# Moving the first two weight roundings inside the first norm of a two-block transformer kernel

## The edit

In the first norm alone, the rounding of chunk 0 is called behind the sixth square of X (d == 5) and no longer behind the exponential that ends `RIN`. The rounding of chunk 1 is called behind the fifth block of A (d == 4) and no longer behind the eighth. Nothing is added or left out.

```diff
                 act.activation(SQ[:, d % 2], X[:, d], ACT.Square).then_inc(*sq.up(s, d))
+                if first and d == 5:
+                    feed()
             act.wait_ge(*sq_sum(s, DB - 1))
             act.activation(RIN[:, :], PS[:, 0], ACT.Ln, bias=EPSC[:, 0:1], scale=1.0 / D).then_inc(*rms_ln.up(s))
             act.wait_ge(*rms_ln(s))
             act.activation(RIN[:, :], RIN[:, :], ACT.Exp, scale=-0.5).then_inc(*rin_x.up(s))
-            if first:
-                feed()
             for d in range(DB):
                 act.wait_ge(*scaled(s, d))
                 act.activation(AHI[:, d], T[:, d % 3], ACT.Identity, bias=0.0 if shift is None else shift[:, d:d + 1]) \
                     .then_inc(*a_hi.up(s, d))
-            if first:
-                feed()
+                if first and d == 4:
+                    feed()
```

## The computation

```python
mod = (jax.nn.silu(c) @ w_mod[l] + b_mod[l]).reshape(B, N_MOD, D_MODEL)
sh1, sc1, gt1, ... = [mod[:, j, None, :] for j in range(N_MOD)]
h = rms_norm(x, g_pre_ffn1[l]) * (1 + sc1) + sh1
x = x + 0.5 * gt1 * rms_norm(swiglu(h, w_gate1[l], w_up1[l], w_down1[l]), g_post_ffn1[l])
...  # a mixer of two attention branches, a second feed-forward part, then the second block
```

## Baseline

| what | value |
|---|---|
| time, median of 3 (lowest to highest) | 3119.48 us (3117.08 to 3122.48) |
| profiled execution: its own time / its span | 3117.67 us / 3116.2 us |
| busy: PE, ACT, DVE, POOL | 95%, 34%, 36%, 40% of the span |
| mean granted TensorE clock | 0.973 |
| chunk 0: its transfer is issued | 9.05 us |
| weight transfers issued in the first 80 us: issue to landing, min / median / max | 4.7 / 17.6 / 26.6 us |
| PE's waits from 36 us to 400 us, all that the view lists | 8.4 and 0.3 us for the low part of chunks, 1.7 and 0.3 us for `MOD` |

### Its profile

One profiled execution on the slowest core, in us unless ns is written; L12 is line 12 of the kernel. 1 busy time (PEld: TensorE's weight loads), 2 busy tenths in 40 slices (PEclk: granted clock), 3 DMA queues, 4 the chain that ended last, 5 costly groups with the idle time before them and its releaser, 6 DMA issues.

```text
span 3116.2 us, 32530 instructions
## 1 busy us (share of the span) xinstructions
PE 2958.5 (95%) x13406; PEld 2365.7 (76%) x13406; DVE 1127.6 (36%) x1951; ACT 1054.7 (34%) x1360; POOL 1242.0 (40%) x932
## 2 busy tenths in 40 slices
PE   7999988999999999989999889999989989899998
PEld 5888866766787788867888668878868867778886
DVE  7344025974224211014220256666641141242201
ACT  3222134344344322233322335445432243332221
POOL 2454532332225344544444324434424435444442
PEclk9999998899999999999999999999999989999999
DMA  6555222111112122222222212112112313212221
GB/s 246 194 205 196 83 79 74 55 55 62 54 55 95 68 95 100 103 81 81 95 95 95 81 65 82 68 68 81 68 54 95 110 66 105 85 68 95 97 104 69
DMA packets 41701, 290.45 MB, mean 93 GB/s; under 512 B 4561, under 2 KB 6865, under 8 KB 9426
## 3 DMA queue, kind: packets, MB, share of 16 engines
q1 hardware_dynamic: 36320, 257.17, 23.3%
q10 hardware_dynamic: 5234, 31.20, 2.5%
HBM read 286.26 MB, written 2.10 MB: 93 GB/s over the span
## 4 chain that ended last, share of the span: by engine, by line
PE 88%; DVE 6%; ACT 3%; DMA 1%; POOL 1%; issue 1%; ACTq 0%; SPq 0%; DVEq 0%
PE PS L208 25%; PE PS L210 24%; PE PS L209 24%; PE PS L1678 2%; DVE TR L355 1%; ACT WHI L181 1%; PE PS L452 1%; PE PS L1695 1%; PE PS L1468 1%; POOL WLO L194 1%; PE PS L2262 1%; DVE X L360 1%; PE PS L1694 1%; PE PS L396 1%; DVE SSQ L343 1%
## 5 line engine op out<-in xcount | busy, mean ns | idle before, releaser
L194 POOL TENSOR_TENSOR WLO<-RAW,WHI 128x512 fp32r<-128x512 f32 x928 | 1241.8, 1369 | 1837.1 <-ACT WHI L181 1836.9
L208 PE MATMUL PS<-AHI,WHI 128*128 128x512 f32 x2376 | 960.2, 404 | 47.9 <-DVE ALO L364 18.5
L210 PE MATMUL PS<-AHI,WLO 128*128 128x512 f32 x2376 | 934.9, 393 | 0.0
L209 PE MATMUL PS<-ALO,WHI 128*128 128x512 f32 x2376 | 934.8, 393 | 0.0
L181 ACT ACTIVATE WHI<-RAW 128x2048 fp32r<-128x2048 f32 x232 | 443.6, 1912 | 530.6 <-DMA RAW<-in_weights 506.8
L208 PEld LDWEIGHTS PS<-AHI,WHI 128*128 128x128 f32 x2376 | 452.3, 190 | 159.9 <-issue 48.5
L209 PEld LDWEIGHTS PS<-ALO,WHI 128*128 128x128 f32 x2376 | 452.3, 190 | 96.6 <-issue 6.9
L210 PEld LDWEIGHTS PS<-AHI,WLO 128*128 128x128 f32 x2376 | 451.5, 190 | 96.6
L208 PE MATMUL PS<-HHI,WHI 128*128 128x512 f32 x704 | 274.8, 390 | 0.3 <-DVE MOD L460 0.3
L210 PE MATMUL PS<-HHI,WLO 128*128 128x512 f32 x704 | 274.9, 390 | 0.0
L209 PE MATMUL PS<-HLO,WHI 128*128 128x512 f32 x704 | 274.7, 390 | 0.0
(11 more groups left out here) (390 smaller groups left out, 3362.2 us busy)
## 6 DMA issues: line engine op xcount, KB each, us to landing
RAW<-in_weights SPq DMA_DIRECT2D x232, 1024.0 KB, 4.8
MW<-in_w_mod ACTq DMA_DIRECT2D x10, 2560.0 KB, 9.5
MWF<-in_w_mod SPq DMA_DIRECT2D x8, 1024.0 KB, 15.2
MW<-in_w_mod SPq DMA_DIRECT2D x1, 2560.0 KB, 29.3
X<-in_xT SPq DMA_DIRECT2D x1, 2048.0 KB, 14.2
out_xT<-X ACTq DMA_DIRECT2D x8, 256.0 KB, 2.0
MEMT<-in_memT ACTq DMA_DIRECT2D x1, 1024.0 KB, 5.5
MASKB<-in_consts ACTq DMA_DIRECT2D x1, 576.0 KB, 3.9
```

The lines of the kernel that those rows point to most:

```text
L194: m = pool.tensor_tensor(WLO[:, n % SLOTS, cols], RAW[:, n % SLOTS, cols], WHI[:, n % SLOTS, cols].bitcast(F32), ALU.subtract)
L208: pe.matmul(out, WHI[:, slot, cols], hi, start=first, stop=False)
L209: pe.matmul(out, WHI[:, slot, cols], lo, start=False, stop=False)
L210: return pe.matmul(out, WLO[:, slot, cols], hi, start=False, stop=last)
```

## Expected

The prediction took the start to be bound by the low parts of the first two chunks; the up product starts 4.4 us earlier, nearly all reaching the end: 3119.5 - 4.3 = 3115.2 us, range 3110 to 3120 us.

## Measured

The edit hardly moved the run time (-0.2%).

| | before | after |
|---|---|---|
| time, median (lowest to highest of 15) | 3119.48 us (3117.05 to 3122.48) | 3111.14 us (3106.93 to 3122.01) |
| ratio after / before, 95% interval | | 0.998 (0.9972 to 0.9988) |
| profiled execution: its own time / its span | 3117.67 / 3116.2 us | 3111.06 / 3109.6 us |
| mean granted TensorE clock | 0.973 | 0.974 |

The account below looks back on a forecast made before the run.

Parts of the forecast that it names:

- The mechanism: Start: rounding chunk 0 early starts TensorE at 41.8 us instead of 46.7; chunk 1 early starts the up product 4.4 us earlier.
- That the norm slips by 0.3 us at most: First norm: rounding chunk 0 behind the sixth square falls into ScalarE's idle time, 1.57 us ahead of the seventh square.
- The last low block at 54.4 us and the up product at 56.2 us: Blocks 5 to 7 share time with GpSimd, about 1.7 us an instruction; the up product starts at 56.2, not 60.6 us.
- That nearly all of it reaches the end: Behind the up product's start TensorE hardly waits, so of 4.4 us earlier some 4.3 us reach the end.
- The time, 3115.2 us: Whole kernel: 3119.5 - 4.3 us; chances 0.22 faster by over 0.2%, 0.74 within 0.2%, 0.04 slower.
- The rival, that pieces of work for blocks 5 to 7 let TensorE fall back to its lower clock: Gate product: 30 more matmuls at 0.43 us against 0.23 cost 6 us, giving 3121 us; slower had chance 0.04.

## Afterwards

### Why the prediction was nearly right, and where its terms were off

The cause of the gain is the earlier start of the first two products. Before, TensorE sat idle for 8.36 us until GpSimd had the low part of chunk 0; after, it waits 3.18 us for VectorE's first block. The up product then began 23.5 us behind the start of the norm's root (`RIN`), when GpSimd had chunk 1; now it begins 19.3 us behind it, when VectorE has the last low block of A. So everything behind comes 4.2 us earlier, in both traces of the changed kernel. With both moves kept and TensorE's start put back by six extra VectorE instructions, the kernel took 3119.84 us beside 3119.39 us of the kernel before (ratio 0.9999, interval 0.9990 to 1.0008): no other effect of the change is seen, though one of up to 3 us would still fit the interval.

- **The mechanism: right.** The prediction said that rounding chunk 0 early lets the gate product start when the first low block of A is there (41.8 us; measured 42.6 us), and that rounding chunk 1 early takes away the wait ahead of the up product. With chunk 0 alone moved the kernel took 3116.01 us (ratio 0.9988) and TensorE waited 1.43 us for chunk 1; with chunk 1 alone, 3117.74 us (0.9995, the interval holds 1) and the 8.37 us of idle time were back. By their traces the moves are worth an estimated 3.1 us and, as the clock stood in that trace, 1.1 us.
- **That the norm slips by 0.3 us at most: mis-sized.** It looked at ScalarE alone, whose rounding did not make the root later at all. The cost came through VectorE: beside GpSimd its instructions for the eighth product of scale and shift took 1.38 us and not 0.50 us, and the first block started 0.74 us later behind the root. The prediction saw this sharing for blocks 5 to 7 and left it out where chunk 0 had moved to. With TensorE kept busy ahead of the norm, so that the norm is faster, the same cost grew and left 1.3 of the 4.2 us.
- **The last low block at 54.4 us and the up product at 56.2 us: 1.0 and 0.6 us too early.** Measured were 55.4 and 56.8 us. Of the 1.0 us, 0.7 us is the term above and 0.3 us the root, which began that much later in this run. The 0.6 us owes something to luck: 54.4 us and six matmuls of 0.23 us are 55.8 us and not 56.2 us, and this slip of 0.4 us took back a part of the miss.
- **That nearly all of it reaches the end: right.** From there on the traces run in parallel but for stretches at the lower clock, and none of the 4.2 us is lost.
- **The time, 3115.2 us: 4.1 us above the median of 3111.14 us, inside the range.** The forecast gain was 4.3 us; the ratio gives 6.2 us (3.7 to 8.7) and, measured again, 4.7 us (1.9 to 7.5). The 4.2 us of the start lie in both intervals. The best chance, 0.74, was given to a change within 0.2%, and the ratio of 0.998 lies on that border.
- **What the forecast has no term for: the lower clock behind the start.** From the small sums right behind the up product to the end, the kernel before needs 3042.1 us and the two traces of the changed kernel 3039.4 and 3038.8 us, 2.7 and 3.3 us less. In the first trace this gain lies near 320 us and between 380 and 575 us, in the second nearly all of it near 2,530 and 2,560 us, so it does not come from one place that the change acts on. That speaks for chance. It isn't settled: the changed kernel with TensorE kept busy ahead of the norm gains at the same two places as the second trace, all three kernels with both moves and an early start have 1.9 us or more less to the end than the other five, and no experiment held the clock fixed.
- **The rival, that pieces of work for blocks 5 to 7 let TensorE fall back to its lower clock: did not happen.** In the first trace of the changed kernel it stayed at 1.2 GHz for 6.1 us of the gate product, up to 48.7 us (before, 5.2 us), and did not fall back. That cost nothing, as the last low block at 55.4 us set the end; waits for the last two blocks cost some 0.4 us.

### What to carry to other kernels

Ask of work on a side engine not only whether the engine that issues it has room, but which engine runs beside what it sets off: here ScalarE's gap was free, and the price was paid by VectorE next to GpSimd. Ask also what ends last once the wait is gone: here it was the low part of chunk 1 before and the last block of VectorE after. Trace each term of a start-up to a common instruction (here the norm's root) before comparing two traces; the runs' own starts differ by more than the change. When a gain of 4 us stands in a kernel whose executions spread over 6 us or more, an experiment that puts only the suspected start back, read by its trace and not by its median alone, says more than another median of the same kernel.

### What the runs showed of the hardware that was not expected

- TensorE's clock in the first 40 us is not the same in each run of the same program. Up to the root, the kernel with chunk 1 alone moved is the kernel before, yet its clock rose at 39.5 us and not at 28.1 us, and its root began 5.7 us later. The rise of the changed kernel came at 28.2 us in one trace and at 33.1 us in the other, and its root began at 37.5 and 39.8 us. Until it rose, four sums took 3.76 us, and 1.96 us behind it. The Trainium skill says in "TensorE: Matmul & The Clock Gate", "Part 1", that the same kernel can show another number of matmuls at the lower clock from run to run; these traces agree.
- The profile shows a granted clock of 1.00 from 20 to 28 us, ahead of the first rise, although four sums of squares took 3.76 us there and 1.96 us behind it. Ahead of the first rise, only the lengths of the matmuls tell the level.
- Four matmuls whose results are not used, put where TensorE would wait at 17 to 22 us, made the kernel before faster by 3.8 us (3115.01 us beside 3118.83 us; ratio 0.9986, 0.9978 to 0.9995), nearly as much as the change did, and the two did not add up (3114.17 us with both). With them TensorE's clock had risen by 22 to 23 us and VectorE's cost beside GpSimd was no longer hidden: TensorE waited 2.89 us for it, and of the 4.2 us of the start 1.3 us were left.
